# A slot of its own for the third weight chunk behind a norm, and the strict mask added to the stick-breaking scores

## The diff under test

Five chunks, the third one (`+ 2`) behind each seam, leave the ring for a slot of their own, which lies over `e2` and `p2`. Their load is issued right behind the last load of the phase before, and their two splits stand ahead of the splits of the first chunk behind the seam. `act_post` and `dve_post` lose theirs. The slot that the third chunk had in the ring goes to the seventh.

```diff
+EXTRA = [BASE[_n] + 2 for _n in ("mix0", "gu3", "gu4", "mix1", "gu5")]
...
 def load(e, n0, i, src, shape):
-            if n0 >= SLOTS:
-                e.wait_ge(S["pe_chunk"], n0 - SLOTS + 1 + 4 * i)
+            if n0 in EXTRA:
+                e.wait_ge(S["pe_chunk"], n0 - 8)
+            elif n0 >= SLOTS:
+                e.wait_ge(S["pe_chunk"], slot_before(n0) + 1 + 4 * i)
...
 act_xffn (and split_lo in dve_xffn):
             for c in range(2 * 11 + NDN):
+                if c == 2 * 11 + NDN - 2 and f < 5:
+                    split_hi(base + 2 * 11 + NDN + 2, 0)
                 if c or f == 2:
                     split_hi(base + c + AHEAD, 0)
...
 act_post (and split_lo in dve_post):
             for kt in range(5, KT):
                 fill_hi(kt, 0)
-            if ahead:
-                split_hi(ahead, 0)
             for kt in range(KT):
                 fill_hi(kt, 1)
...
 act_m2 (and split_lo in dve_m2):
-            wide_straight(act, BASE[f"wout{l}"], 4, split_hi)
+            for k in (2, 3, 6, 4, 5):
+                split_hi(BASE[f"wout{l}"] + k, 0)
...
 the load queue:
                 sp_xffn(2 + 2 * l, ...)
+                sp_extra(f"mix{l}", a["w_in_2"][l])
                 sp_m2(l)
+                sp_extra(f"gu{3 + 2 * l}", a["ffn2_wu_2"][l])
                 sp_xffn(3 + 2 * l, ...)
+                if l + 1 < LAYERS:
+                    sp_extra("gu4", a["ffn1_wu_2"][l + 1])
```

```diff
 scores(n):
-                    if kind != "sb":
-                        for m in pair:
-                            b = (4 + m) * 512
-                            ins = mm(blocks02(ps[:, b:b + 384]), ident_r, rep(negc_r, 2, P), False, True)
+                    for m in pair:
+                        b = (4 + m) * 512
+                        ins = mm(blocks02(ps[:, b:b + 384]), ident_r, rep(negt_r if kind == "sb" else negc_r, 2, P), False, True)
 turn(n), sb:
-                        mm(ps[:, b:b + 256], tri, lk[:, 0:256])
-                        mm(ps[:, b + 128:b + 256], ones, lk[:, 256:384])
-                        mm(ps[:, b + 256:b + 384], tri, lk[:, 256:384])
-                        ins = mm(blocks02(ps[:, b:b + 384]), ident_r, rep(negt_r, 2, P), False, True)
+                        mm(ps[:, b:b + 256], negtri, lk[:, 0:256])
+                        mm(ps[:, b + 128:b + 256], neg1, lk[:, 256:384])
+                        ins = mm(ps[:, b + 256:b + 384], negtri, lk[:, 256:384], False, True)
 dve_m2, first(n), sb:
-                    link(dve.scalar_tensor_tensor(out=e, in0=banks(n, 0, 384), scalar=0.0, in1=e, op0=ALU.max, op1=ALU.add))
-                    dve.tensor_tensor(e, e, rep(sgn, 4, 384), ALU.mult).then_inc(S["sb2"], 1)
+                    dve.scalar_tensor_tensor(out=e, in0=banks(n, 0, 384), scalar=0.0, in1=e, op0=ALU.max, op1=ALU.add).then_inc(S["sb2"], 1)
 pe_m2:
                 if c > 2:
                     quarter(g, q, 0)
+                if c == 17:
+                    scores(0)
                 quarter(g, q, 1)
...
             for n in range(6):
-                scores(n)
+                if n:
+                    scores(n)
```

More of the change, by code:

```diff
@@ L54 @@
 C_ID, C_TRI, C_ONE, C_PERM, C_NEGC, C_NEGT = (i * P for i in range(6))
-C_SGN = 6 * P
-C_COS = C_SGN + 3 * P
+C_NEG1 = 6 * P
+C_COS = C_NEG1 + P
 C_SIN = C_COS + T1
@@ L80, in tables @@
     c[:, C_ID:C_ID + P] = row == col
-    c[:, C_TRI:C_TRI + P] = row >= col
+    c[:, C_TRI:C_TRI + P] = np.where(row >= col, f(-1), f(0))
     c[:, C_ONE:C_ONE + P] = 1
@@ L87, in tables @@
     c[:, C_NEGT:C_NEGT + P] = np.where(row >= col, f(NEG), f(0))
-    strict = np.where(row < col, f(-1), f(0))
-    c[:, C_SGN:C_SGN + 3 * P] = np.concatenate([strict, -np.ones((P, P), f), strict], 1)
+    c[:, C_NEG1:C_NEG1 + P] = -1
     half = ROT // 2
@@ L139, with ring_count, slot_count, slot_before @@
 BOTH = [BASE["out0"] + 2, BASE["out0"] + 3] + [BASE[f"gu{_f}"] + _c for _f in (2, 3, 4, 5) for _c in (20, 21)]
+EXTRA = [BASE[_n] + 2 for _n in ("mix0", "gu3", "gu4", "mix1", "gu5")]
+def ring_count(n0):
+    return n0 + 1 - sum(x < n0 for x in EXTRA)
+def slot_count(n0):
+    if n0 in EXTRA:
+        return EXTRA.index(n0) + 1
+    return n0 // SLOTS + 1 - sum(x < n0 and x % SLOTS == n0 % SLOTS for x in EXTRA)
+def slot_before(n0):
+    n = n0 - SLOTS
+    return n - SLOTS if n in EXTRA else n
 POST_END = [BASE[_n] + dict(PLAN)[_n] for _n in ("dn2", "wout0", "dn3", "dn4", "wout1", "dn5")]
@@ L191, in build_program, with raw_of, hi_of, lo_of @@
         x_end, a_end, y_end = a_at, y_at, y_at + 4 * 48 * T1
+        extra_at = y_at + 4 * 7 * D
+        raw_x, lo_x, hi_x = (place(name, [P, CH], dt, extra_at + off) for name, dt, off in
+                             (("raw_x", F32, 0), ("lo_x", F32R, 0), ("hi_x", F32R, 4 * CH)))
+        def raw_of(n0):
+            return raw_x[:, :] if n0 in EXTRA else raw[:, n0 % SLOTS, :]
+        def hi_of(n0):
+            return hi_x[:, :] if n0 in EXTRA else w_hi[:, n0 % SLOTS, :]
+        def lo_of(n0):
+            return lo_x[:, :] if n0 in EXTRA else w_lo[:, n0 % SLOTS, :]
         ffn_g, = layer_map(y_at, [("ffn_g", [P, 2, 2 * T1])], y_end)
@@ L235, in bank @@
             return ps[:, b * 512:(b + n) * 512].rearrange("p (b c) -> p b c", c=512)
-        ident, tri, ones = cst[:, C_ID:C_ID + P], cst[:, C_TRI:C_TRI + P], cst[:, C_ONE:C_ONE + P]
+        ident, negtri, ones = cst[:, C_ID:C_ID + P], cst[:, C_TRI:C_TRI + P], cst[:, C_ONE:C_ONE + P]
         perm, negc, negt = cst[:, C_PERM:C_PERM + P], cst[:, C_NEGC:C_NEGC + P], cst[:, C_NEGT:C_NEGT + P]
         ident_r, negc_r, negt_r, band_r = (mask_r[:, n, :] for n in range(4))
-        sgn = cst[:, C_SGN:C_SGN + 384]
+        neg1 = cst[:, C_NEG1:C_NEG1 + P]
         eps_c, zero_c, one_c, qg8 = misc[:, 0:1], misc[:, 1:2], misc[:, 2:3], misc[:, 3:4]
@@ L249, in sem, with landed_of, wait_split @@
             S[name] = es.enter_context(nc.semaphore(name))
-        for name in """in_x in_va in_vb memd xsd dgr rbc rcp0 ed ea hrs kd0 ropeq0 ptd pta yrnh raw_q raw_r raw_h w_h0 w_l0 lru_s in_cst in_lru in_ret out_dram raw0 raw1 raw2 raw3 w_hi w_lo pe_chunk pe_tile h_ready stat std rstd
+        for name in """in_x in_va in_vb memd xsd dgr rbc rcp0 ed ea hrs kd0 ptd pta yrnh raw_q raw_r raw_h w_h0 w_l0 lru_s in_cst in_lru in_ret out_dram raw0 raw1 raw2 raw3 w_hi w_lo pe_chunk pe_tile h_ready stat std rstd
             xh xl g1 silu silur act ah al evac hsq hacc
             raw_up0 raw_up1 gmm gsil gact gT fh fl ymm ysq yst yrs yva yvd yT h2 x2h x2l sq2 sa2 vecT gains xT memz masks hb0 xcd gate_mm
-            lru_r lru_i lru_a lru_t lru_m lru_b scan gelu yrnn sqm0 perm0 rc0 vt0 vn0 sc0
+            lru_r lru_i lru_a lru_m lru_b scan gelu yrnn sqm0 perm0 rc0 vn0 sc0
             mx0 ex0 pr0 tr0 pv0 xcat_h xcat_l retsil ropeq ropek vtr vnc rsc rpt rpv rcp rsq rsm rstdr ron rog rog_hi
             fcopy_act sc2 mxh mxl sig qs8 mgm qev qrp qtr qcp vev gev wmm mg mga mpc mtr mx2 ex2 pr2 tr2 ptc2 pv2 ov2 sb1 sb2 sbe sbw dsq dsm
-            dstd dnorm m_hi m_lo chain_dve chain_pool chain_act lamd fint fcopy""".split():
+            dstd dnorm m_hi m_lo raw_xin x_hi x_lo chain_dve chain_pool chain_act lamd fint fcopy""".split():
             sem(name)
         raw_in = [S[f"raw{j}"] for j in range(4)]
+        def landed_of(n0):
+            return S["raw_xin"] if n0 in EXTRA else raw_in[n0 % SLOTS]
+        def wait_split(n0):
+            if n0 in EXTRA:
+                pe.wait_ge(S["x_lo"], EXTRA.index(n0) + 1)
+            else:
+                pe.wait_ge(S["w_lo"], ring_count(n0))
         def chain(e, name):
@@ L287, in load @@
         def load(e, n0, i, src, shape):
-            if n0 >= SLOTS:
-                e.wait_ge(S["pe_chunk"], n0 - SLOTS + 1 + 4 * i)
+            if n0 in EXTRA:
+                e.wait_ge(S["pe_chunk"], n0 - 8)
+            elif n0 >= SLOTS:
+                e.wait_ge(S["pe_chunk"], slot_before(n0) + 1 + 4 * i)
             kt, c = shape
-            dst = raw[:, n0 % SLOTS, 0:kt * c].rearrange("p (k c) -> p k c", c=c)
-            e.dma_start(dst, src).then_inc(raw_in[n0 % SLOTS], 16)
+            dst = raw_of(n0)[:, 0:kt * c].rearrange("p (k c) -> p k c", c=c)
+            e.dma_start(dst, src).then_inc(landed_of(n0), 16)
         def split_hi(n0, i):
@@ L298, in split_hi @@
                 return
-            nc.scalar.wait_ge(raw_in[n0 % SLOTS], 16 * (n0 // SLOTS + 1) + 16 * i)
+            nc.scalar.wait_ge(landed_of(n0), 16 * slot_count(n0) + 16 * i)
             if isinstance(i, int) and n0 in BOTH:
                 nc.scalar.wait_ge(S[f"raw_up{BOTH.index(n0) % 2}"], 16 * (BOTH.index(n0) // 2 + 1))
-            nc.scalar.activation(w_hi[:, n0 % SLOTS, :], raw[:, n0 % SLOTS, :], ACT.Copy).then_inc(S["w_hi"], 1)
+            nc.scalar.activation(hi_of(n0), raw_of(n0), ACT.Copy).then_inc(S["x_hi" if n0 in EXTRA else "w_hi"], 1)
         def split_lo(n0, i):
@@ L307, in split_lo @@
                 return
```

(77 more changed lines are left out.)

## The computation

```python
x = x + 0.5 * rms_norm(swiglu(rms_norm(x, g_ffn1_pre[l]), wg, wu, wd), g_ffn1_post[l])
x = x + rms_norm(hybrid_mixer(rms_norm(x, g_mix_pre[l]), ...), g_mix_post[l])
x = x + 0.5 * rms_norm(swiglu(rms_norm(x, g_ffn2_pre[l]), wg, wu, wd), g_ffn2_post[l])

# stick-breaking attention, one of the three kinds in hybrid_mixer
z = jnp.einsum('bhqd,bhkd->bhqk', qb, k) * scale
strict = kpos[None, :] < qpos[:, None]
log_keep = jnp.where(strict, jax.nn.log_sigmoid(-z), 0.0)
log_surv = lax.cumsum(shifted(log_keep), axis=3, reverse=True)
w = jnp.where(strict, jnp.exp(jax.nn.log_sigmoid(z) + log_surv), 0.0)
out = jnp.einsum('bhqk,bhkd->bhqd', w, v)
```

## Baseline

| what | value |
|---|---|
| time, median of 3 (lowest, highest) | 2118.26 us (2118.2, 2119.11) |
| the profiled execution: time, span | 2118.73 us, 2116.9 us |
| mean granted TensorE clock | 0.993 |
| TensorE busy (PE) | 2059.5 us, 97% |
| VectorE busy (DVE) | 1171.7 us, 55% |
| ScalarE busy (ACT) | 997.2 us, 47% |
| GpSimd busy (POOL) | 283.0 us, 13% |
| HBM traffic over the span | 162 GB/s |
| PE in the chain that ended last | 83% |

### Its profile

The page is one execution under the profiler, slowest core; times in us unless marked ns, Lnnn a source line. Parts: engine busy times, 40 slices in busy tenths (PEclk is TensorE's granted clock), DMA queues, the critical chain, the costliest instruction groups (busy, mean ns, idle before and its releaser), DMA issues.

```text
span 2116.9 us, 27939 instructions
## 1 busy us (share of the span) xinstructions
PE 2059.5 (97%) x11886; PEld 1792.0 (85%) x11886; DVE 1171.7 (55%) x1102; ACT 997.2 (47%) x1074; POOL 283.0 (13%) x194
## 2 busy tenths in 40 slices
PE   8999999999999999999999989999999999999998
PEld 7789999988999998887877878887887787777887
DVE  6754446743554545545555865545554556676553
ACT  5744334334444344435456554445444535556443
POOL 4123401413234210001100010001000210001000
PEclk8999999999999999999999999999999999999999
DMA  7245556532555555554543445554555553345553
GB/s 200 75 137 168 172 179 205 164 120 80 173 165 178 179 177 182 193 182 161 180 139 107 152 153 195 189 179 162 195 180 179 179 176 122 102 172 164 186 183 108
DMA packets 195153, 343.64 MB, mean 162 GB/s; under 512 B 14074, under 2 KB 97308, under 8 KB 194924
## 3 DMA queue, kind: packets, MB, share of 16 engines
q1 hardware_dynamic: 194404, 339.73, 48.7%
q0 software_dynamic: 368, 0.79, 0.2%
q10 hardware_dynamic: 280, 1.66, 0.2%
HBM read 341.10 MB, written 1.05 MB: 162 GB/s over the span
## 4 chain that ended last, share of the span: by engine, by line
PE 83%; DVE 7%; ACT 6%; DMA 3%; issue 1%; POOL 0%; SPq 0%; DVEq 0%; POOLq 0%; ACTq 0%
PE banks L472 15%; PE banks L475 15%; PE banks L473 15%; PE banks L316 9%; PE banks L318 9%; PE banks L317 9%; PE banks L367 3%; DVE w_lo L309 2%; PE banks L1564 2%; ACT w_hi L302 2%; DMA raw<-w_in 1%; ACT e L2244 1%; PE banks L511 1%; DMA raw<-ffn_wg 1%; DMA raw<-ab_w_in 1%
## 5 line engine op out<-in xcount | busy, mean ns | idle before, releaser
L309 DVE TENSOR_TENSOR w_lo<-raw,w_hi 128x2048 fp32r<-128x2048 f32 x320 | 749.5, 2344 | 594.7 <-ACT w_hi L302 594.3
L302 ACT ACTIVATE w_hi<-raw 128x2048 fp32r<-128x2048 f32 x320 | 611.7, 1913 | 689.8 <-DMA raw<-ffn_wd 152.6
L472 PE MATMUL banks<-w_hi,xn_hi 128*128 128x512 f32 x1248 | 493.7, 396 | 11.2 <-DVE w_lo L309 10.6
L473 PE MATMUL banks<-w_lo,xn_hi 128*128 128x512 f32 x1248 | 487.1, 390 | 0.0
L475 PE MATMUL banks<-w_hi,xn_lo 128*128 128x512 f32 x1248 | 482.3, 391 | 0.0
L316 PE MATMUL banks<-xn_hi,w_hi 128*128 128x272 f32 x1104 | 324.3, 294 | 5.0 <-DVE xn_lo L423 5.0
L318 PE MATMUL banks<-xn_hi,w_lo 128*128 128x272 f32 x1104 | 320.5, 290 | 0.0
L317 PE MATMUL banks<-xn_lo,w_hi 128*128 128x272 f32 x1104 | 319.0, 289 | 0.0
L472 PEld LDWEIGHTS banks<-w_hi,xn_hi 128*128 128x128 f32 x1248 | 235.2, 188 | 62.5 <-DVE w_lo L309 14.2
L475 PEld LDWEIGHTS banks<-w_hi,xn_lo 128*128 128x128 f32 x1248 | 234.9, 188 | 49.8
L473 PEld LDWEIGHTS banks<-w_lo,xn_hi 128*128 128x128 f32 x1248 | 235.4, 189 | 46.5
(11 more groups left out here) (336 smaller groups left out, 2496.7 us busy)
## 6 DMA issues: line engine op xcount, KB each, us to landing
raw<-w_in SPq DMA_DIRECT2D x60, 1024.0 KB, 5.1
raw<-ffn_w_gu SPq DMA_DIRECT2D x44, 1024.0 KB, 5.1
raw<-ffn_wd SPq DMA_DIRECT2D x44, 1024.0 KB, 4.8
raw<-ffn_wg SPq DMA_DIRECT2D x40, 1024.0 KB, 5.1
raw<-ffn_wu SPq DMA_DIRECT2D x40, 1024.0 KB, 5.1
raw<-ret_w_in SPq DMA_DIRECT2D x24, 1024.0 KB, 5.2
raw<-ffn_w_down SPq DMA_DIRECT2D x22, 1024.0 KB, 4.9
raw<-ret_w_out SPq DMA_DIRECT2D x8, 1024.0 KB, 4.9
```

The lines of the kernel that those rows point to most:

```text
L302: nc.scalar.activation(w_hi[:, n0 % SLOTS, :], raw[:, n0 % SLOTS, :], ACT.Copy).then_inc(S["w_hi"], 1)
L309: nc.vector.tensor_tensor(w_lo[:, n0 % SLOTS, :], raw[:, n0 % SLOTS, :], w_hi[:, n0 % SLOTS, :].bitcast(F32), ALU.subtract).then_inc(S["w_ ...
L472: pe.matmul(ps[:, (b + n) * 512:(b + n + 1) * 512], xh, h, start=start, stop=False)
L473: pe.matmul(ps[:, (b + n) * 512:(b + n + 1) * 512], xh, o, start=False, stop=False)
```

## Expected

TensorE, busy for 97% of the span, was taken to bound the kernel. Seam waits 10.6, clock 1.7 and stick-breaking 5.3 sum to 17.6 us; 2118.3 - 17.6 = 2100.7 us, stated as 2101 us, between 2097 and 2108.

## Timing with the edit

New time over old: 0.9894, so faster.

The changed kernel took 2096.11 us (median of 4, 2094.72 to 2097.66); beside it the kernel before took 2118.69 us (median of 4, 2118.2 to 2120.08). The ratio is 0.9894, 95% interval 0.9882 to 0.9906: 22.6 us less.

What follows compares the result with a forecast made beforehand.

Steps and rivals of the forecast that it cites:

- TensorE bounds the kernel: Whole kernel: TensorE is busy for 97% of the span, so the change is worth the TensorE waits it removes.
- the splits (1.81 and 2.30 us) and not the load: At five seams: the third chunk's splits on ScalarE and VectorE hold TensorE up, 10.6 us together.
- neither the fills of the second half nor the fourth chunk: Behind the seams: second-half fills come some 4 us earlier, so they and the fourth chunk should not become the next wait.
- the multiply by the signs can be dropped: Stick-breaking, four places: each multiply takes 1.77 us, TensorE waits 1.3 us; dropping it should remove all 5.3 us.
- the mask matmuls only move: Stick-breaking: they go from the turn to the scores, delaying the chain's start and TensorE's arrival alike; no gain or loss.
- the earlier first scores bring nothing: First scores: no gain from issuing them earlier, since the softmax there waits behind a split, not for them.
- The upper end of the range, 2108 us: Behind a seam: allows for three chunk loads in flight, which may land the fifth chunk late.
- The way to a slower kernel: Five seams: third chunk's splits, 4.1 us, delay the first two chunks', adding 20.5 us, about 2121 us; chance of slower 0.03.
- the seams' term: Five seams: 10.6 us of waits for the third chunk's low part, plus 1.7 us of lost clock behind one seam.
- one fall of the clock, 1.7 us: Behind one seam: granted clock fell to 0.66 for 5 us; expected back without the idle time in front.

## Afterwards

### Why the prediction was wrong in size

**The main cause.** The changed kernel is 22.6 us faster (2096.11 against 2118.69 us), and most of it comes from the place of the third weight chunk's two splits in the order of ScalarE and VectorE. A seam is where the output of one phase goes through a norm into the next. There the two splits stood between the fills (the writes of the normed activations) of the first and the second token half, and TensorE stood still for 2.3 us at each of five seams until they were done. With the seams changed alone, the kernel took 2101.97 us against 2119.12 us, 17.2 us less. With the slot and the early load kept, and only the splits put back between the fills of the first and the second token half, it took 2113.2 us, the same as without any change at the seams (2113.01 us). So the early split is what pays; the slot and the early load alone pay nothing. An early split without the slot was not run, but in the kernel before it had nothing to work on: at the third seam the chunk's load landed at 1442.2 us, when the fills of the first half were under way. With the stick-breaking part alone (the strict mask in the scores, the multiply by the signs dropped) the kernel was 6.1 us faster.

**Where the prediction was right.** It said that TensorE bounds the kernel and that only its waits count, that the splits (1.81 and 2.30 us) and not the load end the wait at the seam, that neither the fills of the second half nor the fourth chunk would become the next wait, that the multiply by the signs can be dropped for all of its wait of 5.3 us, that the mask matmuls only move, and that the earlier first scores bring nothing. All of this was seen: the waits for the third chunk's low part (10.6 us) and for the multiply (5.3 us) are gone from the profile's list of waits and no new one came, the stick-breaking stretches gained 5.4 us in the trace, and the softmax waits stayed (4.2 us before, 4.4 us after). The upper end of the range, 2108 us, allowed for slower chunk loads behind a seam. Loads did get slower beside others (those into the own slot took 7.2 and 7.9 us, against 5.1 and 5.2 us for the other chunks of the same weights), but TensorE waited for none of them. The way to a slower kernel, splits of the first two chunks late by 4.1 us behind the third chunk's, did not come: TensorE waits for neither chunk.

**The step that failed: the seams' term, 10.6 + 1.7 = 12.3 us.** The prediction took the five listed waits, 10.6 us, and one fall of the clock, 1.7 us. The trace shows 16.5 us for the five seams, 4.2 us more, in three parts.
- The clock: the prediction said that behind one seam the granted clock fell. It fell behind two of five in that very trace. The stretches read for it began at 1020 us, and the first seam stands at 975 us, where the clock was 0.69 and 0.97 for 5 us each, another 1.7 us. With the stick-breaking part alone, and with the splits put back, it fell behind three seams. So it fell behind 8 of the 15 seams of the three kernels that have the wait, and behind none of the 15 of the three that do not have it. A part of this came back elsewhere: two of the latter three, the seams alone and the changed kernel with a wide table of constants, show one fall each at the merge (the transposes ahead of the mixer's output projection), where none of the former three has one. The Trainium skill, TensorE: Matmul & The Clock Gate, What's actually happening, says that a gate halves TensorE's clock from 2.4 to 1.2 GHz by how busy the engine has been recently; the trace agrees, with starts 0.23 us apart before the 2.3 us gap and 0.43 us apart soon behind it.
- The size of a wait: the list gives 10.6 us for five waits, 2.1 us each. By the starts of the matmuls TensorE reaches the third chunk 2.3 us sooner at each seam, 11.4 us together. The list counts from the listed end of a matmul, which in a dense row lies 0.16 us behind the start of the next one.
- The fourth chunk: at the three seams without a fall of the clock, its splits were late too (at one of them TensorE's starts were 0.48 us apart in place of 0.23 us, until the split had ended), and TensorE reached it another 0.4 us sooner after the change, 1.2 us together. The prediction asked only if this chunk would become a new wait, not if it was one.

Together they make 11.4 + 3.4 + 1.2 = 16.0 us, and some 0.5 us are spread over the matmuls around them.

**The rest of the miss.** With 16.5 us for the seams and 5.4 us for stick-breaking the sum is 21.9 us, 2096.8 us, which lies within the range of the four runs. The profiled execution of the changed kernel was 2.1 us further ahead after 93 us, where the order of the work is unchanged; the granted clock was 0.74 in place of 0.66 from 5 to 25 us and 0.91 in place of 0.83 from 75 to 95 us. The changed kernel also has a narrower table of constants to load. But with the old width it was still 1.6 us ahead there, and with the splits put back, where the table is narrow, only 0.1 us. So this looks like scatter between executions; the table's part was not settled.

**The range.** 2097 us left room for only 4 us of gain beyond the sum. The kernel before alone ranged from 2115.87 to 2120.82 us over 19 runs. A range whose terms carry a clock that falls or doesn't fall, 1.7 us each time, needs at least one or two such steps on its fast side; the upper end had 7 us for a cost that was only imagined.

### What to carry to other kernels

When an engine's wait is priced, take the distance between the starts of its neighbours and not the listed idle time, and look at the granted clock behind every occurrence of the wait: here 10.6 us of listed waits were worth 16.5 us. When work on an in-order engine stands between two pieces that another engine needs, an earlier load may change nothing by itself, as here; the work has to move ahead of the first piece, and here an extra buffer was the price of that. An element-wise step in a chain that the bounding engine waits for could be folded away here for its full wait (5.3 us listed, 5.4 us in the trace, 6.1 us by the run of it alone), as its replacement delayed the chain and the bounding engine alike.

### What the runs showed of the hardware

- A gap of 2.3 us in TensorE's work was followed by half clock, but not each time: behind two of five equal gaps in the kernel before, behind three of five in the kernel with the stick-breaking part alone and in the one with the splits put back. One fall cost 1.7 us. Which seam it hit was mostly the same (the first and the third in each, the fifth in two of the three).
- In the kernel with the seams changed alone, and in the one with the wide table, a fall of the same size stood behind the waits at the merge (granted clock 0.94 and 0.72 over two stretches of 5 us in the former), where the kernel before and the changed one had none:

```profile
1215.00:1220.00 5.00, 3.25 (x16) 0.94 1.00 384
1220.00:1225.00 5.00, 5.00 (x22) 0.72 0.59 225
```

- The runs of one kernel lie within 3 to 6 us, and a lower mean granted clock goes with a longer time: of the 19 runs of the kernel before, the four at 0.991 took 2119.46 to 2120.82 us, and the four at 0.994 or 0.995 took 2115.89 to 2119.33 us.
